# Last norm shared out over three engines, and two bank-opening products moved, in a two-layer encoder with experts

## What was changed

For the tiles 0 to 2 of the last norm (call 3), VectorE stops after the reciprocal and signals; ScalarE scales the bank by rstd into `z`, GpSimd adds the bias row, and the store waits for GpSimd. Tile 3 stays as it was. In both layers, the products that open the banks 4 and 7 move from behind the first tile's sum into it, ahead of the second half of the last expert's remainder; banks 5 and 6 are opened where all four were. In layer 0 TensorE's wait for the taps (read from bank 7) moves with them.

```diff
--- before.py
+++ after.py
@@ -273,6 +273,8 @@
         s_xr3 = sem("x_last_tile_ready")
         s_st_x = sem("x_stored")
         s_out = sem("output_stored")
+        s_cr = sem("last_norm_tile_centred_and_scale_ready")
+        s_fin = sem("last_norm_tile_shifted")
         s_xb = sem("expert_residual_loaded")
         s_yb = [sem(f"results_loaded{t}") for t in range(NT)]
         s_ax = sem("residual_in_bank")
@@ -387,7 +389,10 @@
             def stores(call, targets, source, sem):
 
                 for t in range(NT):
-                    wait_x(sp, call, t)
+                    if call == 3 and t < NT - 1:
+                        sp.wait_ge(s_fin, t + 1)
+                    else:
+                        wait_x(sp, call, t)
                     if call == 3 and t == NT - 1:
                         sp.dma_start(targets[t][:, 0:CG], source[:, t, 0:CG]).then_inc(sem, 16)
                         sp.wait_ge(s_xr3, call + 2)
@@ -615,6 +620,9 @@
                 pe.wait_ge(s_y0, layer + 1)
                 for half in range(2):
                     add_results(0, half)
+                if layer == 0:
+                    pe.wait_ge(s_taps, 1)
+                open_banks(4, 7)
                 pe.wait_ge(s_llo, 4 * (layer + 1))
                 for half in range(2):
                     place_rows(0, half, last_hot, (last_hi, last_lo), True).then_inc(s_ysum, 1)
@@ -1025,7 +1033,7 @@
             late_experts(0, experts(0))
 
             def open_last(layer):
-                open_banks(4, 5, 6, 7).then_inc(s_open, 1)
+                open_banks(5, 6).then_inc(s_open, 1)
 
             def conv_T(t):
                 wait_x(pe, 1, t)
@@ -1072,7 +1080,6 @@
                         ins.then_inc(s_bank, 1)
 
             first_tile_sum(0)
-            pe.wait_ge(s_taps, 1)
             open_last(0)
             tile_sum(0, 1)
             conv_T(0)
@@ -1430,10 +1437,19 @@
             mixer_norm(1)
             late_experts(1, experts(1))
             act.activation(warm[:, 1, 2:3], eps_ln[:, :], ACT.Sqrt)
+
+            def scaled_out(t):
+                act.wait_ge(s_cr, t + 1)
+                act.activation(z[:, t, :].rearrange("p (b n) -> p b n", b=2), ps[:, 2 * t:2 * t + 2, :], ACT.Copy,
+                               scale=rstd[:, t:t + 1]).then_inc(s_act, 1)
+
             root(3, 0)
             last_residuals(1)
-            for t in range(1, NT):
+            scaled_out(0)
+            for t in range(1, NT - 1):
                 root(3, t)
+                scaled_out(t)
+            root(3, NT - 1)
 
 
         @block.vector
@@ -1488,6 +1504,9 @@
                                                        op0=ALU.subtract, op1=ALU.mult))
                     dve.wait_ge(s_std, NT * call + t + 1)
                     do(dve.reciprocal(rstd[:, t:t + 1], std[:, t:t + 1]))
+                    if call == 3 and t < NT - 1:
+                        dve.engine_nop().then_inc(s_cr, 1)
+                        return
                     parts = (slice(0, 1), slice(1, 2)) if call == 3 and t == NT - 1 else (slice(0, 2),)
                     for part in parts:
                         dve.scalar_tensor_tensor(out=halves(z[:, t, :])[:, part], in0=total(t)[:, part],
@@ -2232,6 +2251,10 @@
             norm_weights(2, ln1_g[1], ln1_b[1])
             norm_end(2)
             experts(1)
+            pool.wait_ge(s_lnp, 16 + 32 * 4)
+            for t in range(NT - 1):
+                pool.wait_ge(s_act, 2 + t)
+                pool.tensor_tensor(z[:, t, :], z[:, t, :], ln_b[:, :], ALU.add).then_inc(s_fin, 1)
 
 
 _INS = ["x_prompt", "x_sample", "router_w", "router_b", "mlstm_w_in", "mlstm_b_gate", "mlstm_norm_g", "mlstm_w_out",
```

## What the kernel has to compute

```python
x = _layer_norm(ALPHA * x + mix, ln1_g[i], ln1_b[i])
ffn = _grouped_moe(x, router_w, router_b, moe_w_gu, moe_w_down)
x = _layer_norm(ALPHA * x + ffn, ln2_g[i], ln2_b[i])

def _layer_norm(x, g, b):
    mu = jnp.mean(x, axis=-1, keepdims=True)
    var = jnp.mean(jnp.square(x - mu), axis=-1, keepdims=True)
    return (x - mu) * lax.rsqrt(var + LN_EPS) * g + b
```

## Where the time went without the edit

| | |
|---|---|
| time, median of 3 runs | 854.45 us (853.59 to 854.54) |
| profiled execution, time | 853.59 us |
| profiled execution, span | 851.8 us |
| PE / DVE / ACT / POOL busy | 98% / 67% / 50% / 17% of the span |
| chain that ended last | PE 91%, DVE 6%, ACT 2%, DMA 1% |
| ScalarE pass over 128x1024 from PSUM (L1280), mean | 1027 ns |

### Its profile

How to read it: one execution, slowest core, us unless ns; L and a number is a source line. 1 busy time by engine, 2 the same in 40 slices (tenths; PEclk the granted TensorE clock), 3 DMA queues, 4 the chain that set the end, 5 groups by cost and what they waited for, 6 DMA issues and landing times.

```text
span 851.8 us, 10040 instructions
## 1 busy us (share of the span) xinstructions
PE 837.3 (98%) x4026; PEld 683.5 (80%) x4026; DVE 572.9 (67%) x730; ACT 428.2 (50%) x431; POOL 147.0 (17%) x132
## 2 busy tenths in 40 slices
PE   9999999999999999999999999999999999999996
PEld 6888888888888678888876988888888578888874
DVE  4542434356766689999997635415666699999988
ACT  4433232343531368888885131121313388888862
POOL 2400000001400113334313300000000222332213
PEclk9999999999999999999999999999999999999999
DMA  9993313112369299999969733220247599999964
GB/s 343 359 368 99 99 51 98 50 50 61 113 222 352 110 359 370 357 352 353 336 252 359 284 99 99 99 98 1 99 157 312 167 393 336 371 363 321 324 260 184
DMA packets 80691, 193.36 MB, mean 227 GB/s; under 512 B 8099, under 2 KB 8287, under 8 KB 80512
## 3 DMA queue, kind: packets, MB, share of 16 engines
q1 hardware_dynamic: 67488, 159.46, 51.8%
q0 software_dynamic: 13152, 33.19, 10.7%
HBM read 178.95 MB, written 29.38 MB: 245 GB/s over the span
## 4 chain that ended last, share of the span: by engine, by line
PE 91%; DVE 6%; ACT 2%; DMA 1%; issue 0%; SPq 0%; DVEq 0%; ACTq 0%
PE ps L516 61%; PE ps L926 10%; PE ps L867 3%; PE ps L693 2%; PE ps L678 2%; PE ps L895 1%; PE ps L782 1%; PE ps L579 1%; DVE xt_lo L1892 1%; DVE w_lo L1451 1%; PE ps L599 1%; PE ps L604 1%; PE ps L910 1%; PE ps L775 1%; PE ps L851 1%; PE ps L533 1%
## 5 line engine op out<-in xcount | busy, mean ns | idle before, releaser
L1451 DVE TENSOR_TENSOR w_lo<-arena,w_hi 128x2048 fp32r<-128x2048 f32 x99 | 227.2, 2297 | 121.1 <-ACT w_hi L1127 119.7
L1127 ACT ACTIVATE w_hi<-arena 128x2048 fp32r<-128x2048 f32 x100 | 191.6, 1916 | 157.8 <-PE ps L516 149.8
L516 PE MATMUL ps<-w_hi,xt_hi 128*128 128x512 f32 x480 | 192.4, 401 | 0.0
L516 PE MATMUL ps<-w_hi,xt_lo 128*128 128x512 f32 x480 | 187.4, 390 | 0.0
L516 PE MATMUL ps<-w_lo,xt_hi 128*128 128x512 f32 x480 | 187.1, 390 | 0.0
L516 PE MATMUL ps<-xt_hi,w_hi 128*128 128x512 f32 (+1 forms) x304 | 116.5, 383 | 0.0
L516 PE MATMUL ps<-xt_hi,w_lo 128*128 128x512 f32 (+1 forms) x304 | 115.0, 378 | 0.0
L516 PE MATMUL ps<-xt_lo,w_hi 128*128 128x512 f32 (+1 forms) x304 | 114.9, 378 | 0.0
L516 PEld LDWEIGHTS ps<-w_hi,xt_lo 128*128 128x128 f32 x480 | 90.1, 188 | 19.3
L516 PEld LDWEIGHTS ps<-w_lo,xt_hi 128*128 128x128 f32 x480 | 90.3, 188 | 17.6
L516 PEld LDWEIGHTS ps<-w_hi,xt_hi 128*128 128x128 f32 x480 | 90.2, 188 | 17.5
(11 more groups left out here) (255 smaller groups left out, 1104.0 us busy)
## 6 DMA issues: line engine op xcount, KB each, us to landing
arena<-in_moe_w_gu SPq DMA_DIRECT2D x64, 1024.0 KB, 16.1
arena<-in_moe_w_down SPq DMA_DIRECT2D x32, 1024.0 KB, 17.1
arena<-in_mlstm_w_in SPq DMA_DIRECT2D x16, 1024.0 KB, 7.1
arena<-in_conv_w_in SPq DMA_DIRECT2D x12, 1024.0 KB, 10.9
expert_out<-ln_b POOLq DMA_DIRECT2D x8, 1024.0 KB, 13.7
arena<-expert_out SPq DMA_DIRECT2D x16, 512.0 KB, 7.2
arena<-in_mlstm_w_out SPq DMA_DIRECT2D x4, 1024.0 KB, 5.0
x_of_experts<-arena SPq DMA_DIRECT2D x8, 512.0 KB, 10.2
```

The lines of the kernel that those rows point to most:

```text
L516: ins = pe.matmul(out, a, b, start=first and n == 0, stop=last and n == 2)
L1127: act.activation(w_hi[:, parity, :], raw(slot), ACT.Copy).then_inc(s_hi, 1)
L1451: dve.tensor_tensor(w_lo[:, parity, :], raw(slot), w_hi[:, parity, :].bitcast(F32), ALU.subtract).then_inc(s_lo, 1)
```

## A guess before measuring

The prediction took VectorE as the bound in the last norm: the end gains 0.3 to 1.0 us, less a layer-0 loss of 0 to 0.45 us, about -0.45 us net, giving 854.0 us, range 852.8 to 855.2.

## Measured

About level: a run takes 0.32% more time than it did.

The kernel got slower: 857.58 us (median of 6 runs, 857.09 to 858.09) against 854.49 us (median of 6 runs, 853.59 to 854.89), a ratio of 1.0032 with a 95% interval of 1.0021 to 1.0043. The profiled execution took 857.58 us with a span of 855.7 us; before, it was 853.59 us with 851.8 us, and this was the fastest run of the kernel before.

What follows compares the result with a forecast made beforehand.

Steps and rivals of the forecast that it cites:

- VectorE's chain would end 1.0 us earlier: Last norm: without three VectorE passes, the second half of the last statistics ends near 845.3 instead of 846.28, 1.0 us earlier.
- The moved openings would fill no real hole: Before the last remainder: fp32 additions run until 831.84, so moving two openings (0.45 us) gains nothing; the last product stays.
- The forecast loss of 0 to 0.45 us in layer 0: Layer 0: first transposes wait for VectorE's tile 0, so the moved openings can reach the path, losing 0 to 0.45 us.
- Tile 2's store would leave late, just ahead of tile 3's: Kernel's end: tile 2's store leaves near 847.2 instead of 845.11, before tile 3's halves at about 847.7 and 848.4.
- the forecast issue at 847.2: Last norm: tile 2's store issues near 847.2, after ScalarE's pass of about 1.03 us and GpSimd's adds of 4.89 us.
- the forecast 0.3 to 1.0 us: Kernel's end: gain from the shorter VectorE chain after the late stores take part back, before the layer-0 loss.
- the 2.45 us assumed: Last norm: time taken for each GpSimd add, from 4.89 us for two adds.
- The step that failed: Kernel's end: 1 MB of stores from 847.2 lands near 851.1, against 851.4 before, so the end gains 0.3 to 1.0 us.
- The way named for a slower end: Layer 0 loses 0.45 us and GpSimd's adds take 3 us or more, delaying tile 3's stores: 855.6 us; slower, chance 0.10.

## Review

### Why the prediction was wrong

A time of 854.0 us was forecast (range 852.8 to 855.2), within 0.2% of the kernel before; it was 857.58 us, 0.32% slower (0.21 to 0.43%).

The main cause: the program ends when the last engine has passed its closing drain, the instruction behind all others of an engine's stream, and GpSimd's takes 7.6 us from the end of that stream. Before, GpSimd's last add ended at 838.9 and its drain at 846.5, hidden behind a last store that had landed at 851.4. The bias add of tile 2 moved the end of GpSimd's work to 847.8 and the drain to 855.5, 3.7 us after the stores, and the span ended 0.2 us later. It is shown by a kernel that differs from the one before only in that GpSimd waits for the last norm and then clears 128 words, 0.1 us of work that nobody waits for: it took 859.8 us against 854.86. A wait alone at that place, with no operation behind it, cost as much in the profile (the drain then lasted 7.59 us and ended at 857.7, the span at 857.9) and more in the median (861.18 against 854.35, for a reason that is not shown). With the three bias adds left out, the rest of the change took 853.65 against 854.86; with two tiles shared out and not three, the loss was gone too (854.4 against 854.35), as the drain then ended at 851.5. With the norm shared out and the openings left where they were, the loss was there (857.09 against 854.86).

Point by point:

- VectorE's chain would end 1.0 us earlier because three passes of 1.28 us go and TensorE's last product then sets the start of the last statistics: right. The statistics ended at 846.15 and not 846.28, in a profile in which TensorE's products ran 1.0 us later (845.02 against 844.00), so the gain against TensorE is 1.15 us, and VectorE waited 0.51 us for the last product.
- The moved openings would fill no real hole: right. From the fp32 additions of tile 0 in layer 1 to the last product's start TensorE took 14.04 us before (829.96 to 844.00) and 14.05 after (830.97 to 845.02). The forecast loss of 0 to 0.45 us in layer 0 had the right size: with the openings moved and nothing else, tile 0's statistics came 0.47 us later and TensorE's first transposes about 0.2 us (both counted from the remainder of the last expert's result), too little to show in that kernel's time (854.72 against 854.86).
- Tile 2's store would leave late, just ahead of tile 3's, and take part of the gain back: right. Shifted by TensorE's 1.0 us, the forecast issue at 847.2 is 848.2; it was 847.86. Tile 3's halves took 2.5 us to land and not 2.0, and the last store was seen landed at 851.8, 0.6 us earlier against TensorE than before, inside the forecast 0.3 to 1.0 us. GpSimd's add took 2.34 to 2.38 us, near the 2.45 us assumed. The Trainium skill, GPSIMD Engine Reference, section 3.1 (Elementwise), gives 4497 ns for an fp32 add of 2048 elements in a row. Half of it, 2.25 us, is an estimate for 1024; the trace's mean is 2.37 us, 5% more.
- The step that failed: "1 MB from 847.2 lands near 851.1, against 851.4 before. So the end gains 0.3 to 1.0 us". It takes the landing of the last store for the end of the program, and puts what GpSimd has to do behind its last add at nothing. That held for the kernel before, where all engines but SyncE were through with their closing work by then; after the change GpSimd's drain ended 3.7 us behind the landing. The profile before had this drain in it, 8.8 us long from 837.7, among the closing instructions; it does not count as busy time, and the chain of waits did not pass through it.
- The way named for a slower end, slow adds of GpSimd that hold back tile 3's stores (855.6 us), was not what happened: the adds were no slower than assumed, and the last store left 0.14 us earlier than before in span time.

The sum, from the two profiles: TensorE's end came 1.0 us later in this execution, 0.6 us were gained from there to the landing, and 3.5 us more lay between the landing and the end (SyncE's last wait is 3.7 us and was 0.2); together 3.9 us of span. Of TensorE's 1.0 us, 0.7 us is there at the fp32 additions of tile 0 in layer 0 (start at 454.84 before, 455.57 after), ahead of any changed instruction. By layer 0's first transposes it is 0.98 us (461.97, 462.95), and these 0.25 us more are about what the openings alone cost there (0.2 us). So the change itself makes 0.25 - 0.6 + 3.5 = 3.1 us of it, and the medians differ by 3.1 us; from one profile each, so close an agreement is in part luck.

What stays open: what GpSimd does in these 7.6 us. The runs show that it doesn't depend on what stood last in the stream; whether it depends on how many transfers GpSimd had issued before was not tried.

### What to carry to other kernels

Before work is moved to an idle engine at the end of a kernel, look at what that engine has to do after its last instruction. Here GpSimd's last work had to end 7.6 us before the last store landed. Work for GpSimd that ended at 843.8 was free in this kernel; work that ended at 847.8 kept the other engines waiting for 3.7 us after the last store had landed; and a late wait on GpSimd with no work behind it cost as much as a late operation. An idle engine's slack ends where its closing work has to begin, and rows that don't count as busy can set the end.

### What the runs showed of the hardware

GpSimd's closing drain ended 7.6 to 7.7 us after the end of its stream in all eight kernels, with adds, a clearing of 128 words or only a wait in front of it. The drains of the other engines ended with their last work. In the profile after the change TensorE's lasted 5547 ns from 839.9, to 845.4, where its last product ends (845.02 + 0.40); ScalarE's 324 ns, with its last root of 0.29 us in it; VectorE's 1447 ns, with its last two passes of 1.41 us in it; and SyncE's 7 ns.
